# Adaptive-norm weights in paired quarters on VectorE, and a new order inside the delta-rule steps

## The diff under test

1. **w_ada for the mixer** comes in four groups (quarters) of 8 loads. A group q holds the columns q*512 to q*512+511 of the shift and of the scale, so the k-blocks 4q to 4q+3 can go on as soon as it is summed. Each 1 MB load is issued as two DMAs of 0.5 MB whose runs are 2 KB. All of it is multiplied on VectorE: two instructions of 1024 columns per load, 64 in all. `ada_cols` is gone.
2. **Order of phase A.** VectorE's order is a list, A_ORDER; the parts of w_in are put in the order of the quarters (A_PARTS, A_BLOCKS: 84 matmuls per quarter), and the buffers are given by when A_ORDER frees them. TensorE transposes all four blocks of x ahead of its first sum.
3. **Steps.** The rest of a step's background runs behind the next step's D. The first inverse guess X comes ahead of R; TensorE waits for R (`r_ready`) behind the first product of level 0. ScalarE splits the step's first two weight parts ahead of the exponential.
4. **Gated output of the first group** moves into step 4, level 4; TensorE waits for it only in step 7. ScalarE's root for it moves to level 3 of step 4.

```diff
-ADA_GROUPS = [(4, 2), (0, 2), (6, 1), (2, 1), (7, 1), (3, 1)] + [(sl, 2) for sl in range(8, 24, 2)]
-N_FIRST = 6
+ADA_GROUPS = [(q, 4 + q) for q in range(4)] + [(sl, sl + 1) for sl in range(8, 24, 2)]
+N_FIRST = 4
+A_ORDER = [("ada", n) for n in range(8)]
+for _q in range(4):
+    A_ORDER += [("mods", _q), ("shift", 4 * _q), ("lo", 3 * _q), ("shift", 4 * _q + 1)]
+    _next = [("ada", n) for n in range(8 * _q + 8, 8 * _q + 16)] if _q < 3 else []
+    A_ORDER += _next[:1] + [("shift", 4 * _q + 2), ("lo", 3 * _q + 1), ("shift", 4 * _q + 3)]
+    A_ORDER += _next[1:2] + [("lo", 3 * _q + 2)] + _next[2:]
+MIX_LOADS = []
+for _q in range(4):
+    MIX_LOADS += [("ada", n) for n in range(8 * _q, 8 * _q + 8)]
+    MIX_LOADS += [[("w", 0), ("w", 1)], [("w", 2)], [("w", 3), ("w", 4)], [("w", 5)]][_q]
...
+A_PARTS = [(0, 0), (0, 1), (1, 0), (2, 0), (2, 1), (1, 1), (3, 0), (3, 1), (4, 0), (5, 0), (5, 1), (4, 1)]
...
+                    if b - a > 1:
+                        for k in range(2):
+                            sp.dma_start(dst[:, k], src[:, k]).then_inc(mix_landed(at)[0], 16)
+                        return
...
-            turn_x(0)
...
+            for b in range(4):
+                turn_x(b)
             ada_sums(8)
-            turn_x(3)
-            ada_cols(1)
-            ada_sums(16)
...
             for part in range(2 * N_A):
                 first_part(part)
-                if part in (2, 4, 6, 8):
-                    n = 16 + 4 * (part // 2)
-                    ada_cols(part // 2 + 1)
-                    ada_sums(n)
+                if part in (2, 5, 8):
+                    ada_sums(8 * (part // 3 + 2))
...
-                    if g:
-                        pe.wait_ge(S["ygdn_ready"], 1)
...
                 if last_c:
                     pe.wait_ge(S["q_ready"], g + 1)
                     pe.wait_ge(S["fq_ready"], 2)
+                    if g:
+                        pe.wait_ge(S["ygdn_ready"], 1)
...
                     if l:
                         pe.wait_ge(S["xt_ready"], n * (NL - 1) + l)
+                    else:
+                        pe.wait_ge(S["r_ready"], n + 1)
                     pe.wait_ge(S["ys_ready"], n * NL + l + 1)
...
+                hi(part)
+                hi(part + 1)
                 act.wait_ge(S["dif_ready"], n + 1)
                 A(D_t, D_t, ACT.Exp).then_inc(S["d_ready"], 1)
...
-                hi(part)
-                hi(part + 1)
                 for l in range(NL):
...
                 TS(D_t, D_t, 0.0, None, ALU.min).then_inc(S["dif_ready"], 1)
+                for _ in rest:
+                    pass
                 run(bg, before[0])
...
-                ch(TT(heads(ta_t), heads(Up_t), over_heads(cs(C_MU)), ALU.mult))
-                ch(TT(heads(XT_t), over_heads(ident), heads(ta_t), ALU.subtract))
+                ch(TT(heads(XT_t), heads(Up_t), over_heads(cs(C_MU)), ALU.mult))
+                v.wait_ge(S["lt_done"], n + 1)
+                ch(TT(heads(ta_t), heads(G[0][:, :]), over_heads(cs(C_ML1)), ALU.mult))
+                TT(heads(X_t), over_heads(ident), heads(ta_t), ALU.subtract).then_inc(S["x_ready"], 1)
+                TT(heads(XT_t), over_heads(ident), heads(XT_t), ALU.subtract)
+                v.wait_ge(S["x_ready"], n * NL + 1)
                 v.wait_ge(S["ks_done"], n + 1)
                 ch(TT(heads(ta_t), heads(G[4][:, :]), egc, ALU.mult))
                 v.wait_ge(S["tok_evac"], n + 1)
-                ch(TT(R_t, R_t, ta_t, ALU.subtract))
-                v.wait_ge(S["lt_done"], n + 1)
-                ch(TT(heads(ta_t), heads(G[0][:, :]), over_heads(cs(C_ML1)), ALU.mult))
-                TT(heads(X_t), over_heads(ident), heads(ta_t), ALU.subtract).then_inc(S["x_ready"], 1)
+                TT(R_t, R_t, ta_t, ALU.subtract).then_inc(S["r_ready"], 1)
...
                     if l == 4 and n == NCK:
                         q_norm(1, GRP + 2 + n)
+                        v.wait_ge(S["oss_ready"], 1)
+                        v.wait_ge(S["acc_free_act"], TOKENS.index(("gate", 0)) + 1)
+                        gt = gate_t[:, 0:512]
+                        ch(TT(gt, gt, G[1][:, :], ALU.mult))
+                        ch(TT(heads(gt), heads(gt), over_free(st[:, 12:16]), ALU.mult))
+                        TT(heads(gt), heads(gt), over_heads(gain_rows[:, HD:2 * HD]), ALU.mult)\
+                            .then_inc(S["ygdn_ready"], 1)
...
                         nc.vector.memset(S_t, 0.0).then_inc(S["state_ready"], 1)
-                        for _ in bg:
-                            pass
-                    v.wait_ge(S["oss_ready"], g + 1)
+                        return bg
+                    v.wait_ge(S["oss_ready"], 2)
...
-                for _ in bg:
-                    pass
+                return bg
```

More of the change, by code:

```diff
@@ L87 @@
 NB = len(FBLK)
-ADA_GROUPS = [(4, 2), (0, 2), (6, 1), (2, 1), (7, 1), (3, 1)] + [(sl, 2) for sl in range(8, 24, 2)]
-N_FIRST = 6
-ADA_LOADS = [(g, r) for g, (_, ns) in enumerate(ADA_GROUPS) for r in range(4 * ns)]
-ADA_END = [sum(4 * ns for _, ns in ADA_GROUPS[:g + 1]) for g in range(len(ADA_GROUPS))]
-N_ADA0 = ADA_END[N_FIRST - 1]
+ADA_GROUPS = [(q, 4 + q) for q in range(4)] + [(sl, sl + 1) for sl in range(8, 24, 2)]
+N_FIRST = 4
+N_ADA0 = 8 * N_FIRST
 ADA_BEHIND = [0] * 9 + [2, 2] * 4 + [3, 3] * 4 + [4, 4, 4, 4, 3, 3, 2]
@@ L152, in conv_at @@
     return h if kind == "k" else 4 + h
-def on_pe(n):
-    g, r = ADA_LOADS[n]
-    return g < N_FIRST and r >= 3 * ADA_GROUPS[g][1]
-def ada_ops(n):
-    return sum(4 // ADA_GROUPS[ADA_LOADS[m][0]][1] for m in range(n) if not on_pe(m))
 def ada_full(n):
-    return sum(end <= n for end in ADA_END)
+    return n // 8
 class Chain:
@@ L356, in mix_landed @@
         def mix_landed(at):
-            return raw_in[MIX_SLOT[at]], 16 * MIX_SLOT[:at + 1].count(MIX_SLOT[at])
+            dmas = [2 if m < ("ada", N_ADA0) and m[0] == "ada" else 1 for m in MIX_LOADS]
+            return raw_in[MIX_SLOT[at]], 16 * sum(dmas[a] for a in range(at + 1) if MIX_SLOT[a] == MIX_SLOT[at])
         def ffn_place(wn):
@@ L589, in ada_sums @@
                         pe.wait_ge(S["ada_taken"], ada_n)
[L590 to L591 removed]
+                    pe.wait_ge(S["ada_step"], 16 * (ada_n + 1))
+                    for c in range(8):
                         last = mm(nb[:, c:c + 1], ada_acc[ada_n][:, c * P:(c + 1) * P], ones[:, 0:1],
@@ L1100, in h_high @@
                         hi(parts[k])
-            h_high(1, range(0, 8), {3: 2, 7: 3})
-            for p in range(4, 8):
-                hi(p)
-            h_high(2, range(8, 12), {11: 8})
-            hi(9)
-            h_high(3, range(12, 16), {13: 10})
-            for p in (11, 12, 13):
+            for q in range(4):
+                hi(3 * q)
+                hi(3 * q + 1)
+                h_high(q + 1, range(4 * q, 4 * q + 4), {4 * q + 3: 3 * q + 2})
+            for p in (12, 13):
                 hi(p)
@@ L1540, in ada @@
                     at = MIX_AT["ada", n]
-                    g, r = ADA_LOADS[n]
-                    ns = ADA_GROUPS[g][1]
-                    total = ada_acc[g][:, 0:512 * ns]
-                    for kk in range(4 // ns):
-                        k = r * (4 // ns) + kk
+                    g = n // 8
+                    total = ada_acc[g]
+                    for kk in range(2):
+                        k = n % 8 * 2 + kk
                         if kk == 0:
@@ L1637, in _ @@
-            ada_take(6)
-            mix_scale(12, 16)
-            shift(12, 13)
-            lo(10)
-            shift(14, 15)
-            lo(11)
+            for kind, n in A_ORDER:
+                if kind == "ada":
+                    run(ada(n, n + 1), 2)
+                    if n == 4:
+                        v.wait_ge(S["vec_t"], 2)
+                        copy(vec[:, P:5 * P], G[1][:, :]).then_inc(S["vec_ready"], 1)
+                        copy(vec[:, 5 * P:6 * P], G[4][:, 0:P]).then_inc(S["vec_ready"], 1)
+                        v.wait_ge(S["vec_ready"], 3)
+                elif kind == "mods":
+                    if n == 0:
+                        v.wait_ge(S["fab_split_hi"], 1)
+                        TT(fab_lo[:, :], fab_raw[:, :], fab_hi[:, :].bitcast(F32), ALU.subtract)\
+                            .then_inc(S["fab_split_lo"], 1)
+                        v.wait_ge(S["own_in"], 16)
+                    ada_take(n + 1)
+                    mix_scale(4 * n, 4 * n + 4)
+                elif kind == "shift":
+                    shift(n)
+                else:
+                    lo(n)
```

172 lines of the change are left out of this document (51 added, 121 removed).

## The computation

```python
mod = silu(c) @ w_ada + b_ada            # 2048 x 12288 weights, one row c
sh_m, sc_m, ga_m, sh_f, sc_f, ga_f = split(mod, 6)
h = rms_norm(x, norm_mix_pre) * (1 + sc_m) + sh_m
proj = h @ w_in                          # FoX q,k,v,f and delta-rule q,k,v,a,b,gate
# gated delta rule per head and chunk:
decay = exp(min(gc_t - gc_s, 0))
low   = strict_lower((k_beta @ k.T) * decay)
sol   = solve(low + I, rhs)              # the inverse is built up by levels
attn  = (q @ k.T) * decay
v_new = u - w @ state;  o = q_dec @ state + attn @ v_new;  state = state * gl + k.T @ v_new
o_b = rms_norm(o_b, gdn_out_norm) * silu(gate_b)
y = concat([o_a, o_b]) @ w_out           # o_a: forgetting attention
x = x + ga_m * rms_norm(y);  then the conv FFN with its own modulation
```

## Baseline

| | us |
|---|---|
| three runs | 1408.88, 1413.66, 1408.79; median 1408.88 |
| the profiled execution | 1422.6, of which its slowest core's span is 1420.8 |
| spans of the eight cores | 1394.8 to 1420.8 |
| TensorE busy on the slowest core | 1201.4 (85%) |
| VectorE, ScalarE, GpSimd busy | 1015.1 (71%), 686.0 (48%), 232.0 (16%) |
| DMA | 326.85 MB, mean 230 GB/s |

### Its profile

The page is one execution under the profiler, slowest core; times in us unless marked ns, Lnnn a source line. Parts: engine busy times, 40 slices in busy tenths (PEclk is TensorE's granted clock), DMA queues, the critical chain, the costliest instruction groups (busy, mean ns, idle before and its releaser), DMA issues. The chain is left out here.

```text
span 1420.8 us, 15104 instructions; the slowest of 8 cores (1394.8 to 1420.8 us)
## 1 busy us (share of the span) xinstructions
PE 1201.4 (85%) x5694; PEld 904.6 (64%) x5694; DVE 1015.1 (71%) x1337; ACT 686.0 (48%) x867; POOL 232.0 (16%) x154
## 2 busy tenths in 40 slices
PE   0679989889888886988998887986999989898986
PEld 0667777767767674877786675754555655555553
DVE  0529457866786666577657667586789898989797
ACT  4323215636343544522233123475677776677766
POOL 2003100021312120233221000000022111222110
PEclk9658879999999998999999888997888888889898
DMA  9982835555464636455747897589999999999980
GB/s 242 309 277 81 271 114 178 149 161 180 132 186 143 207 120 184 126 178 185 216 142 217 270 289 237 196 261 316 328 332 333 336 328 336 331 337 329 334 298 15
DMA packets 144648, 326.85 MB, mean 230 GB/s; under 512 B 5586, under 2 KB 61058, under 8 KB 138366
## 3 DMA queue, kind: packets, MB, share of 16 engines
q1 hardware_dynamic: 141952, 316.06, 68.7%
q0 software_dynamic: 2016, 5.60, 2.3%
q10 hardware_dynamic: 608, 4.23, 0.9%
HBM read 325.31 MB, written 0.56 MB: 229 GB/s over the span
## 5 line engine op out<-in xcount | busy, mean ns | idle before, releaser
L1517 DVE TENSOR_TENSOR w_lo<-raw,w_hi 128x1024 fp32r<-128x1024 f32 x188 | 236.1, 1269 | 79.1 <-ACT w_hi L1052 78.6
L1517 DVE TENSOR_TENSOR w_lo<-raw_ffn,w_hi 128x1024 fp32r<-128x1024 f32 x170 | 230.3, 1373 | 37.6 <-ACT w_hi L1052 37.0
L1052 ACT ACTIVATE w_hi<-raw 128x1024 fp32r<-128x1024 f32 x196 | 201.8, 1054 | 111.5 <-DMA raw<-w_in 60.0
L1052 ACT ACTIVATE w_hi<-raw_ffn 128x1024 fp32r<-128x1024 f32 x192 | 201.1, 1058 | 87.8 <-PE acc L1010 37.3
L544 PE MATMUL acc<-x_hi,w_hi 128*128 128x512 f32 x416 | 175.9, 423 | 9.8 <-DVE w_lo L1517 9.3
L546 PE MATMUL acc<-x_lo,w_hi 128*128 128x512 f32 x416 | 175.2, 421 | 0.0
L548 PE MATMUL acc<-x_hi,w_lo 128*128 128x512 f32 x416 | 172.7, 415 | 0.0
L1558 DVE SCALAR_TENSOR_TENSOR ada_one<-raw,cond,ada_one 128x1024 f32<-128x1024 f32 (+1 forms) x105 | 142.1, 1354 | 27.6 <-DMA raw<-w_ada 24.5
L1477 POOL TENSOR_TENSOR work<-work,cst 128x512 f32<-128x512 f32 x48 | 73.1, 1531 | 188.6 <-PE G L574 127.4
L544 PEld LDWEIGHTS acc<-x_hi,w_hi 128*128 128x128 f32 x416 | 82.9, 199 | 27.9 <-issue 11.9
L1026 PE MATMUL G<-w_hi,hid 128*128 128x512 f32 x176 | 80.4, 457 | 21.0 <-DVE w_lo L1517 16.4
(11 more groups left out here) (366 smaller groups left out, 2314.4 us busy)
## 6 DMA issues: line engine op xcount, KB each, us to landing
raw<-w_ada SPq DMA_DIRECT2D x78, 1024.0 KB, 6.2
raw_ffn<-w_up SPq DMA_DIRECT2D x63, 1024.0 KB, 11.1
raw<-w_in SPq DMA_DIRECT2D x46, 1024.0 KB, 6.3
raw_ffn<-w_down SPq DMA_DIRECT2D x33, 1024.0 KB, 10.4
raw<-w_up SPq DMA_DIRECT2D x25, 1024.0 KB, 10.8
raw<-w_out SPq DMA_DIRECT2D x16, 1024.0 KB, 6.6
raw<-w_down SPq DMA_DIRECT2D x11, 1024.0 KB, 10.8
kv<-w_in SPq DMA_DIRECT2D x10, 1024.0 KB, 8.1
```

What stands on the lines that cost most here:

```text
L1052: A(part_at(w_hi, part), src_of(part), ACT.Copy).then_inc(S["hi_ready"], 1)
L1517: TT(part_at(w_lo, part), src_of(part), part_at(w_hi, part).bitcast(F32), ALU.subtract)\
```

## Expected

The first stage was taken as bound by a ring of load, product, sum, modulation and free buffer, the steps by TensorE's waits. Gains of 41 and 22 us, 63 in all, gave 1345.9 us, range 1326 to 1372.

## On the chip

The kernel now needs 3.6% less time.

| | before | after |
|---|---|---|
| median | 1408.96 us (4 runs, 1408.79 to 1413.66) | 1358.56 us (4 runs, 1356.48 to 1361.2) |
| ratio | | 0.9636, 95% interval 0.9609 to 0.9662 |
| profiled execution | 1422.6 us | 1359.4 us |

A forecast was written before the change was run, and what follows sets the result against it.

The forecast's parts named there:

- The pause of the stream behind load 10: First stage: load 10 must wait for load 7's product; if it doesn't land in time, the stream pauses 1 to 3 us.
- VectorE's quarter of 32.7 us: First stage: VectorE's products, shifts, splits, modulation, waits and 2.7 us of GpSimd contention make 32.7 us per later quarter.
- rival A: First stage: VectorE is the bound at 38 us a quarter, gain 25 + 22, time 1362 us; chance 0.13.
- Runs of 2 KB are as fast as those of 4 KB: yes: First stage's loads: splitting into 2 KB runs costs no rate, 313 GB/s against 306, so 3.43 us a load.
- X before R: Steps: X no longer waits for four VectorE instructions, gain 9 us; R waited for later costs 2.
- D first: Steps: VectorE's leftover no longer stands before D, removing 7.5 us of TensorE's 8.3 us wait for Up.
- the backlog: Steps: shorter steps give VectorE's splits less room, a loss of 3 us.
- The gated output: Start of step 4: 9.5 of TensorE's 11.7 us wait are won, plus 2 of slow matmuls behind it; 11.5 us.
- B: Rival: the steps give only the gated output back, gain 41 + 11, time 1357 us; chance 0.10.
- C: Rival: denser steps lower the granted clock to 0.89, costing 35 us, time 1381 us; chance 0.08.
- D: Rival: the first stage's load stream collapses to 6.2 us a load, time 1427 us, slower than before; chance 0.04.
- E: Rival: in the first stage VectorE still loses 11 us a quarter to TensorE's sum, time 1379 us; chance 0.05.

The follow-up runs named there:

- Experiment 5: Changed kernel with shortened w_ada products, each load one DMA with 4 KB runs instead of two with 2 KB (output not the reference's): last modulation at 149.7 us.
- experiment 4: Changed kernel with most of the mixer's w_ada products on VectorE cut to 64 of 1024 columns (output not the reference's): last modulation at 170.1 us.
- experiment 11: Changed kernel with all edits of the steps put back except X ahead of R: 1378.3 us, ratio 0.9753, steps 459.8 us.
- experiment 7: Changed kernel with X put back behind R: 1379.15 us, ratio 0.977, steps 460.7 us.
- experiments 8: Changed kernel with VectorE's leftover background back at the step's end, ahead of the next D: 1359.83 us, ratio 0.9628, steps 442.8 us.
- 9: Changed kernel with ScalarE's two splits of a step back behind the exponential: 1359.61 us, ratio 0.9626, steps 442.2 us.
- 10: Changed kernel with both the leftover background at the step's end and ScalarE's splits behind the exponential: 1371.9 us; steps 450.9 us on six cores.
- experiment 6: Changed kernel with the first group's gated output, its root and TensorE's wait put back to step 3 and step 4's start: 1371.2 us, ratio 0.9717.

## Looking back

### Why the prediction was right and where not

**The first stage** was to gain 41 us and gave 24 on the slowest core (226.0 to 201.8) and 19.4 in the mean. The last modulation was forecast at 163.5 and came at 180.98 on core 1, 177.6 in the mean. What follows it was rightly taken as unchanged (20.9 us against 21.6). The 14.1 us of the mean, with the 0.5 that were added to 163.0, are 14.6, in three steps:
- *The first modulation* at 64.9: 67.5, 2.6 late. In seven other kernels with this first stage it comes at 64.8 to 67.9, so this is scatter as much as error.
- *The pause of the stream behind load 10*, "1 to 3 us" and then counted at nothing: the second modulation is 38.3 us behind the first in the mean, 2.4 over the quarters that follow. This was a cover that was not there: the share at 60 to 80 us is 0.79 in the mean, 0.66 on core 1. Experiment 5 closes the hole with longer runs.
- *VectorE's quarter of 32.7 us*: 35.9, three times 3.2. The 16 products came out right (20.0 + 2.7 forecast; 22.7 in the rows, as 0.74 + 2.40 + 3.51 + 5.30 + 10.73). The four shifts take 5.1 instead of 3.0 us: two of them took 1.78 us beside GpSimd, and I had stretched the products only. The waits are 4.5 instead of 2.8, as the sum at half clock is a stall of its own (3.73).

The price of GpSimd was misread from the earlier trace rows. The 1257 ns there are a mean of a mixture: of these 11 products on core 6, six took 1.65 to 1.78 us and five, at most in part beside GpSimd, 0.75. The shifts of the kernel before showed the same. DVE's timeline of before, core 6, where the earlier trace rows has GpSimd at work from 106.89 to 113.65, and then GpSimd's of after, core 1, beside the shift at 112.32 and the product at 114.81:

```profile
105.17 1.42 DVE L1577 SCALAR_TENSOR_TENSOR xnT<-work,mod,xnT 128x512 f32<-128x512 f32 x2 [0.86 <-ACT xnT L1089]
...
107.63 3.45 DVE L1577 SCALAR_TENSOR_TENSOR xnT<-work,mod,xnT 128x512 f32<-128x512 f32 x2
```

```profile
112.31 1.26 POOL L1440 TENSOR_TENSOR x_lo<-xnT,x_hi 128x512 fp32r<-128x512 f32 x1 [28.97 <-ACT x_hi L1081]
114.86 1.27 POOL L1440 TENSOR_TENSOR x_lo<-xnT,x_hi 128x512 fp32r<-128x512 f32 x1 [1.29 <-ACT x_hi L1081]
```

Two shifts take 1.42 us alone and 3.45 beside GpSimd. In after each of the four GpSimd instructions of a quarter costs VectorE 0.9 to 1.1 us, whether it meets a shift (0.75 to 1.79) or a product (1.28 to 2.40): 4.1 us a quarter, and not 2.7. That the products met their 22.7 is partly luck: 2.1 of the 2.7 are GpSimd's, and the rest is that in a row of them each takes 1.33 to 1.34 us.

So rival A, VectorE as the bound, was the truer picture of the later quarters, at 35.9 and not 38 us; it has the last modulation at 179, and 177.6 came. The gain is 24 between the slowest cores, against its 25. *"Runs of 2 KB are as fast as those of 4 KB: yes"* was wrong, by 7% of the rate. It compared 306 GB/s at 80 to 100 us with 313 at 160 to 180, and took the first for 4 KB. But in that window, too, 37.0 of the 48.7 MB that the eight cores load come in packets of 2 KB; the 4 KB loads had nearly ended. It cost the sum little: 3.43 us a load stood against 3.6 measured in experiment 4 (104 us for 29 loads). But the way out of this stage was missed. A slip without effect: the "about 137 us" for a full stream divide 42 loads of 1.049 MB by the rate as if they were 42 MB; at 3.43 us each they are 144.

**The steps** were to gain 22 us and gave 28.5, within the bounds of 5 to 32. *X before R*, 9 - 2 = 7, was under-sized: 13.3 by experiment 11, 16.1 by experiment 7. The waits of 13.1 us were at hand, and I took a part of them; nearly all went (2.4 left), and the loss of 2 for R is the 1.8 us that TensorE waits for it in after. The waits that went are 10.7 of the 13.3 us; what the other 2.6 are isn't shown. *D first*, 7.5, less 1 for ScalarE's splits and 3 for the backlog, makes 3.5, against 6.3; but it isn't D's gain, as either edit alone gives 8 to 9 (experiments 8 and 9 against 10), and both together 2 less. *The gated output* at 11.5 was right on the wait (11.7 to 2.2) and is 8.9 in the chain; in the changed kernel as it stands it is worth 0 to 1 on cores at the same clock: the stop is 7.65 us there, as the leftover no longer stands before the gated output, and step 3-4 is only 1.9 us longer with it and 4-5 1.4 shorter. Where the rest of the 7.65 us is hidden isn't shown. The terms overlap, and that they came near as a sum is partly luck.

**The other rivals.** B (steps give only the gated output) fell with experiment 7. C fell: the granted clock in steps 0 to 3 is 0.97 to 1.00, higher than before, and lower only in 4-5 (0.90 against 0.95), the one stretch under the forecast's mark of 0.93. D fell by the DMA rates. E fell: the sum is a wait of 3.7 us, not 11. That nothing behind the steps is tied to a fixed time held: the part behind them took 639.5 us.

**The anchor.** From profile to profile the forecast was 1359.6 and 1359.4 was measured. That agreement is empty: 10 us of it is the disturbed stretch behind the steps in the profile of before, and by the medians the miss is 12.7. By stretches the sum was too high by 21.6 in the first stage, and too low by 6.5 in the steps and by 1.0 between: 14.1 in all, where the medians say 12.7.

### What to carry to other kernels

Where two resources come out level in the sum (160.5 and 163.0 us here), stretch every instruction of the slower one that runs beside a contending engine, and add each stall between them, since the slack that would hide them is gone. Take the price of such a meeting from single instructions, not from a group's mean, which mixes those that met with those that didn't. An edit's worth is that of the chain that it stands in: undo it alone and undo it with its neighbours, as three edits that each cost nothing to undo were worth 15 us together. Kernels with the same code up to there differ by 3 us at the first modulation, so what an edit moves is measured from a point ahead of it. Where loads are to go faster, look at their contiguous runs too: here 4 KB in one DMA in place of 2 KB in two brought the last modulation forward by 20 us once the products were short, as much as the change gave in the first stage. Whether any of that comes with the full products isn't shown.

### What the runs showed of the hardware beside that

- The granted clock fell to 0.81 in steps 0 and 1 on four of the eight cores in one run (2, 3, 6, 7) and on two in another (6, 7), and those two steps took 64 to 67 us each instead of 58 to 64; the other cores went on at 0.95 to 1.00. The Trainium skill (TensorE: Matmul & The Clock Gate, Part 1) tells of a limiter that takes a whole die to 13/16. The value is the same; the cores are not those of one die but two of each, or two of one. All four cores of a die went down together elsewhere: to a mean of 0.78 to 0.80 on cores 4 to 7 in one execution of experiment 6.
- A VectorE shift of 512 columns took 1.78 us beside one GpSimd instruction of 1.26 us and 0.74 alone; a product of 1024 columns took 2.40 and 1.28. The loss is about the same, 1.0 to 1.1 us, so it goes by the meeting and not by the width.
- Between 60 and 100 us one DMA packet of 2 KB takes 104 ns, in one DMA a load or in two, and one of 4 KB 193 to 195 ns.
